# Another order of heads and segments in the attention of layer 0

**Profiler page.** The page is one execution under the profiler, slowest core; times in us unless marked ns, Lnnn a source line. Parts: engine busy times, 40 slices in busy tenths (PEclk is TensorE's granted clock), DMA queues, the critical chain, the costliest instruction groups (busy, mean ns, idle before and its releaser), DMA issues.

```text
span 1837.3 us, 24302 instructions
## 1 busy us (share of the span) xinstructions
PE 1720.4 (94%) x9174; PEld 1189.6 (65%) x9174; DVE 862.4 (47%) x1394; ACT 657.3 (36%) x1019; POOL 0.5 (0%) x5
## 2 busy tenths in 40 slices
PE   6999997999999999999899989999899989998886
PEld 2777664897888888988657526665258635873323
DVE  6443877654333333645776405652059405950001
ACT  4222547343222222434465105652048304840001
POOL 0000000000000000000000000000000000000000
PEclk9999999999999999999999899999999999999997
DMA  9563900023233223225732497667999799979994
GB/s 366 171 232 92 375 32 19 13 82 126 63 98 126 92 64 98 93 92 161 275 126 70 185 409 275 243 220 287 410 409 400 269 411 409 403 281 410 409 410 192
DMA packets 118834, 408.62 MB, mean 222 GB/s; under 512 B 13632, under 2 KB 21568, under 8 KB 118720
## 3 DMA queue, kind: packets, MB, share of 16 engines
q1 hardware_dynamic: 118720, 407.07, 59.5%
HBM read 405.98 MB, written 1.05 MB: 222 GB/s over the span
## 4 chain that ended last, share of the span: by engine, by line
PE 73%; DMA 15%; DVE 6%; ACT 4%; issue 2%; SPq 1%; DVEq 0%; ACTq 0%
DMA ring<-in_moe 14%; PE bank L1083 7%; PE bank L1082 7%; PE bank L1084 7%; PE bank L1550 6%; PE bank L1704 3%; PE bank L1706 3%; PE bank L1705 3%; PE bank L1023 3%; PE bank L1025 3%; PE bank L1024 3%; DVE region L2445 2%; PE bank L1591 2%; DMA ring<-in_ada 1%; PE bank L1603 1%
## 5 line engine op out<-in xcount | busy, mean ns | idle before, releaser
L2801 DVE TENSOR_TENSOR w_lo<-ring,w_hi 128x1024 fp32r<-128x1024 f32 x198 | 237.7, 1224 | 57.6 <-ACT w_hi L2081 56.2
L1550 PE MATMUL bank<-ring,region 128*64 128x512 f32 x480 | 220.5, 600 | 28.7 <-DMA ring<-in_moe 26.7
L2081 ACT ACTIVATE w_hi<-ring 128x1024 fp32r<-128x1024 f32 x198 | 207.5, 1059 | 80.4 <-PE bank L1706 32.8
L1554 PE MATMUL bank<-ring,region 128*64 128x512 f32 (+1 forms) x480 | 194.8, 536 | 0.0
L1550 PEld LDWEIGHTS bank<-ring,region 128*64 128x64 f32 x480 | 60.2, 137 | 159.0 <-issue 155.7
L1803 ACT ACTIVATE f_hi<-ring 128x1024 fp32r<-128x1024 f32 x76 | 70.1, 944 | 243.5 <-PE bank L1084 243.5
L1082 PE MATMUL bank<-h_hi,ring_lo 128*128 128x512 f32 (+1 forms) x384 | 144.1, 375 | 1.5 <-DVE ring_lo L2238 1.5
L1083 PE MATMUL bank<-h_hi,f_hi 128*128 128x512 f32 (+1 forms) x384 | 144.4, 376 | 0.0
L1084 PE MATMUL bank<-h_lo,f_hi 128*128 128x512 f32 (+1 forms) x384 | 143.5, 374 | 0.0
L1569 PE MATMUL bank<-ring,region 128*64 128x512 f32 x220 | 114.5, 613 | 18.3 <-DMA ring<-in_moe 16.9
L2238 DVE TENSOR_TENSOR ring_lo<-ring,f_hi 128x1024 fp32r<-128x1024 f32 x76 | 81.1, 1082 | 92.6 <-ACT f_hi L1803 92.6
(11 more groups left out here) (429 smaller groups left out, 3413.9 us busy)
## 6 DMA issues: line engine op xcount, KB each, us to landing
ring<-in_moe SPq DMA_DIRECT2D x534, 512.0 KB, 9.9
ring<-in_ada SPq DMA_DIRECT2D x96, 512.0 KB, 7.5
ring<-in_ffn SPq DMA_DIRECT2D x60, 512.0 KB, 3.6
ring<-in_win SPq DMA_DIRECT2D x50, 512.0 KB, 4.7
ring<-in_wo SPq DMA_DIRECT2D x16, 512.0 KB, 8.8
x<-in_x SPq DMA_DIRECT2D x4, 1024.0 KB, 10.9
ring<-in_ffn SPq DMA_DIRECT2D x16, 192.0 KB, 2.6
out_x<-h SPq DMA_DIRECT2D x4, 256.0 KB, 2.6
```

The lines of the kernel that those rows point to most:

```text
L1550: m = pe.matmul(bank[0:HALF, :], xe[:, k, :], s_left[:, c0:c0 + 512], start=(k == 0), stop=(k == KD - 1), tile_position=(0, 0))
L1554: m = pe.matmul(bank[HALF:P, 0:w], xe[:, k, :], s_right[:, c1:c1 + w], start=(k == 0), stop=(k == KD - 1), tile_position=(0, HALF))
L2081: act.activation(w_hi[:, n % PARTS, :], slab, ACT.Copy).then_inc(hi_made, 1)
L2801: dve.tensor_tensor(w_lo[:, n % PARTS, :], ring[:, raw % SLOTS, :], plain(w_hi[:, n % PARTS, :]), ALU.subtract).then_inc(lo_made, 1)
```

**Old kernel.**

| | us |
|---|---|
| median of three runs | 1841.74 |
| profiled execution | 1839.18 |
| its span, first to last instruction | 1837.3 |
| TensorE matmuls busy | 1720.4 (94%) |
| VectorE busy | 862.4 (47%) |
| ScalarE busy | 657.3 (36%) |
| attention turns 1 to 17 of layer 0 | about 285 to 338 in the span |

**Computes.**

```python
def block_attention(qn, qr, kn, kr, v):
    ...
    def one_block(blk):
        qn_b, qr_b = blk
        s = jnp.einsum('bqhd,bkhd->bhqk', qn_b, kn) + jnp.einsum('bqhr,bkr->bhqk', qr_b, kr)
        p = jax.nn.softmax(s.astype(F32) * MLA_SCALE, axis=-1)
        return jnp.einsum('bhqk,bkhd->bqhd', p.astype(v.dtype), v)
...
# in token_mix; the second call is made in layer 0 alone
att_l = block_attention(qn_l, qr_l, jnp.concatenate([kn_c, kn_l], axis=1),
                        jnp.concatenate([krr_c, krr_l], axis=1), jnp.concatenate([v_c, v_l], axis=1))
att_c = block_attention(qn_c, qr_c, kn_c, krr_c, v_c)
...
mix_lat = jnp.concatenate([att_l, four_l, rec_l.astype(att_l.dtype)], axis=-1)
x = (x + m_lat[2] * (mix_lat @ w_out[layer])).astype(dt)
```

**Patch.** The list of units is in another order. Before, layer 0 had its eight context units first and then its eight latent units. Now it has two context heads, the same two heads of the latent segment, the next two context heads, and so on. Pairs still share a segment. Layer 1, which has latent queries alone, keeps its order. Every loop that walks the list, and the order in which banks are handed out, follow; what hangs on the number of the turn stays at its turn.

```diff
 def attention_units(layer):
-    return [(h, s) for s in query_segments(layer) for h in range(HEADS)]
+    return [(2 * j + i, s) for j in range(HEADS // 2) for s in query_segments(layer) for i in range(2)]
```

**Predicted.** The prediction took VectorE, with short waits for ScalarE's exponentials, to set the pace in layer 0's attention stage, about 53 of 1837 us. It summed 1841.7 - 1 + 1.5 to about 1842 us, range 1836 to 1847 us.

**Outcome.** About level: a run takes 0.26% more time than it did.

The kernel with the new order took 1841.8 us (median of 12 runs, 1835.41 to 1843.78); the kernel before took 1835.93 us in 12 runs (1833.15 to 1843.33; two of the three known ahead, 1841.74 and 1843.33, were the second highest and the highest of the twelve). The two medians lie 5.87 us apart; the ratio, estimated from all the runs, is 1.0026, with a 95% interval of 1.0016 to 1.0036: slower by about 4.8 us, within half a per cent. In a later comparison the same new order had 1.0003 (0.9992 to 1.0014), so the 4.8 us themselves need an explanation in two parts: what the order costs in every execution, and what varies.

What follows compares the result with a forecast made beforehand.

Steps and rivals of the forecast that it cites:

- the sum: Whole kernel: 1841.7 us, less 1 us of gain, plus 1.5 us of loss, about 1842 us.
- a net +0.5 us: Layer 0 attention stage: a gain put at 1 us against a loss of 1 to 2 us, entered as -1 + 1.5.
- The step that VectorE sets the pace in both parts, and that nothing waits for TensorE: Layer 0 attention: VectorE, 83% busy in both parts, sets the pace; TensorE's idle 31% of the context part delays nothing.
- The busy shares of the two parts: Layer 0 attention: TensorE busy 13.1 of 19.1 us (context), 31.0 of 34.0 (latent); VectorE 15.8 and 28.1.
- The gain of 1 us from weight copies under latent turns: Layer 0: half the 1.08 us output-weight copies on ScalarE fall under latent units, VectorE taking 3.8 us, not 2.35.
- The loss from ScalarE's backlog, 1 to 2 us at three places: Context units following latent ones: ScalarE needs about 3.6 us against VectorE's 2.35, three times, once with a weight copy.
- The banks in mixed order: Layer 0 attention, slow case: banks taken in mixed order add for TensorE as much again as the crossings' stalls.
- its slow case: Seven crossings each stall VectorE 1.3 us, banks add as much: 18 us at most, some 1860 us; over 0.5% slower: 0.04.
- the stage's loss reaches the end whole: Behind layer 0's attention only the start moves and the weight ring is full, so the sum reaches the end whole.

**Why the forecast time held and its mechanism did not.**

**The outcome.** The forecast was 1842 us and no change beyond half a per cent, and the kernel took 1841.8 us at a ratio of 1.0026 (1.0016 to 1.0036). The class is right. That the time itself met the forecast was luck: the sum started from 1841.7 us, the median of three runs, and twelve runs of the kernel before gave 1835.93 us. What was forecast for the change was a net +0.5 us; the comparison gave about +4.8 us, and what could be tied to the change in the traces is +2.0 us.

**The main cause, shown.** Turn n of the attention stage runs here from VectorE's first maximum of unit n to that of the next unit. The stage is longer by 2.03 us in the new order at the full clock: 54.46 us in two separate executions against 52.43 us before, with VectorE's work the same (44.0 for 43.9 us). It is lost in three turns, 5, 9 and 13, those of the second context unit behind a latent pair. The larger part is lost in two of them to TensorE. TensorE makes the values of a pair two and three turns after its scores, so the long values of a latent pair (1.95 us, for 1.08 us of a context pair) come into a context turn. They start only when ScalarE has copied the last transposes (TensorE idle 1.22 us before them in turn 9), and behind them stand the transposes of a context unit and the scores of the next latent unit, whose first maximum VectorE is due to take. VectorE's context turn is too short to cover that: it waited 0.92 us in turn 9 and 0.68 us in turn 13 for TensorE.

With half of the value products left out for the three latent pairs whose values fall into these turns, and all else the same, turn 9 fell from 4.04 to 3.18 us and turn 13 from 3.72 to 2.96 us, and the stage by 1.70 us; the same cut in the old order, where the latent values fall into latent turns, took 0.54 us off. So 1.16 of the 2.03 us hang on where the long values fall. These values are late as well as long, and no run shortened the copies ahead of them, so how the waits of turns 9 and 13 divide between the two is open; a backlog of ScalarE is not what makes them late. Ahead of the copies for turn 13 ScalarE itself waited 0.72 us for VectorE, and with the weight copies moved away from there the copies for turn 9 came only 0.05 us earlier behind VectorE's maximum. With four heads of each segment in turn, and so one return to context units and not three, the stage lost 0.92 us and not 2.03.

**The step that VectorE sets the pace in both parts, and that nothing waits for TensorE.** This is the step that failed. It holds for the order before, where VectorE waits nowhere in the stage for TensorE, and it was carried over to an order in which TensorE's work of one kind meets VectorE's work of the other. The busy shares of the two parts said nothing about that, since the shift of two turns between scores and values is in the code and not in the shares. The Trainium skill, in Perfetto Trace Analysis, section Optimization Strategy, says that where the most contended engine changes between regimes, performance may be improved by interleaving them. Here TensorE was 69% busy in the context part and 91% in the latent part, the two were interleaved, and the stage became 2.03 us longer; the measurement decides, and in this pipeline the interleaving did not pay.

**The gain of 1 us from weight copies under latent turns.** The prediction expected ScalarE's copies of output weights to hold VectorE less once half of them lay under the longer latent turns. There was at most half of that to gain. In the order before VectorE waited 0.29 or 0.30 us for the exponentials in the four context turns with a weight copy right ahead of them and 0.17 us in the other three, about 0.5 us in all. Net it did not come: over the whole stage VectorE's waits for ScalarE, of 0.15 us and more, add up to 2.42 us before and 2.82 us in the new order.

**The loss from ScalarE's backlog, 1 to 2 us at three places.** The prediction added two copies, two exponentials and a weight copy to 3.6 us of ScalarE against 2.35 us of VectorE. In turn 5 of the new order these pieces add up to 3.5 us entry by entry, but the entries overlap, and from the start of the first to the end of the last it was 2.93 us. The loss came in one place. In turn 5 VectorE waited 0.78 us for the exponentials, for 0.30 us in the context turns before, and the turn took 4.30 us for 3.81: 0.49 us. In turns 9 and 13 there is no weight copy in the turn ahead or only its tail, and the wait is 0.17 us. With half of the value products of turn 5 left out the turn stayed at 4.30 us, so ScalarE alone is enough to hold it. But without the weight copy the long values would hold part of it: in a run with the weight copies moved, and with products of ones in TensorE's holes, the turn took 4.85 us and the values began 0.77 us later than the copies allowed, so an estimate for the turn is 4.1 us. Over the whole stage VectorE's waits for TensorE went from none to 1.60 us (0.92 in turn 9, 0.68 in turn 13) and its waits for ScalarE up by 0.40 us, together 2.00 of the 2.03 us.

**The banks in mixed order.** The prediction priced them in its slow case, and they cost nothing that the traces show: TensorE's waits in the stage at the full clock are for ScalarE's copies (8.1 us in all before, 7.4 in the new order) and for VectorE's scaled probabilities (0.9 and 3.1 us).

**What the prediction left out: TensorE's clock.** In the one profiled execution of the first comparison the granted clock fell twice inside the stage, to 0.59 and 0.53 over the stretches shown, and two groups of latent values took 3.40 and 3.50 us for 1.95. That made 3.03 of the 5.06 us by which the stage had grown there, and a reader of those two traces alone would have called it the cause. Two further executions of the same kernel had the same idle time before the same products (2.27 us before the values of turn 5) and no drop. The Trainium skill, in TensorE: Matmul & The Clock Gate, Part 1, says that the activity window behind the gate is free-running and does not start anew with the kernel, and that the point at which the clock rises varies from run to run for that reason. The three traces of one program, one with drops in the stage and two without, agree that it varies, and show it for the falls; the reason they do not show.

**What stays open.** 2.0 of the first comparison's 4.8 us are the order's own. The other 2.8 us were not found again: in a later comparison the same kernel had a ratio of 1.0003 (0.9992 to 1.0014). Clock drops are the likeliest carrier, which is argued and not shown: of the twelve runs of the first comparison the fastest, 1835.41 us, had a mean clock of 0.990 and the two slowest, 1843.57 and 1843.78 us, had 0.984 and 0.985, and two executions with the same stage of 54.46 us had spans of 1841.0 us with a clock of 0.987 and of 1836.0 us with 0.992. But whether the new order draws more drops than the old was not shown; products of ones in TensorE's holes, cut to fit, gave 1.0008 (0.9998 to 1.0019) beside 1.0003 for the order without them, and so no gain. For the same reason the prediction's claim that the stage's loss reaches the end whole can't be judged to 2 us.

**What to carry to other kernels.**

In a software pipeline, write down for each turn what every engine does in it, with the lag of each engine's work in units, before the order of units is changed: alternating long and short units pairs one engine's long work with another's short turn if the lag is two units and the groups are two units long, and then it is the engine that is last in each turn that adds up, as in turns 9 and 13 here, and not the mean busy share. The waits of VectorE that two traces of the new order show at the full clock agree to 0.01 us, and such a wait is evidence; a difference that sits in a stretch of low granted clock needs a second trace of the same kernel before it is called a cause. A change of 2 us in 1840 us also needs more than one comparison: the same kernel gave 1.0026 and 1.0003 here.

**What the runs showed of the hardware that was not expected.**

- TensorE's clock may fall to its lower level in one execution and not in another at the same place of the same program, with the same 2.27 us of idle time in front: one of three traces of the new order had it in the stage, twice.
- A clock drop cost time in one place and nothing in another. In the old order a drop over 3.40 us (granted clock 0.52) left turns 5 and 6, in which VectorE waits for no product, at 3.82 and 2.28 us, for 3.81 and 2.29 without it; in the new order drops over similar stretches, with long value products in them that were waited for, cost 1.38 us in turn 5 and 1.55 us at the end of the stage.
- A filler product of 512 columns took 0.94 us in a row of two (1.88 us), and not the 0.59 us that a single entry of the timeline shows; each such product has two entries. Fillers sized by the entry let the products behind them begin 0.57 us after the copies that they need, and 0.14 us without fillers.
